# Moving four projection pieces of the second head ahead of the second token group's pieces, on the odd cores

## What was changed

On the odd cores the second head (`HEADS[1]`, head 1) gets another order of pieces, with v cut into 3, 3 and 4 blocks of 128 tokens instead of 4, 4 and 2. Its first four pieces (k of the first group, v of blocks 6 to 8, k of `XA`, v of blocks 9 to 11) need the first group and `XA` alone. They now stand in a list `intro`, behind the first four pieces of head 0 (k, v 9 to 11, k of `XA`, v 6 to 8) and ahead of the rest of head 0 (q, k, q, v). They are taken out of the work that `fill_plan` spreads over head 0's attention. VectorE's 16 normalised tiles, which stood together behind the second piece, are divided: 4 behind the second, 6 behind the fourth and 6 behind the sixth piece of `intro`. On the even cores `n_front` is 0 and the order stays as it was.

```diff
@@ pieces(h), odd cores
+            if h == HEADS[1]:
+                vs = [list(range(i, i + 3)) for i in (6, 9)] + [list(range(12, 16))]
+                seq = [("k", ks[0]), ("v", vs[0]), ("k", dict(x=XA, c0=0, n=256, dst=768, g=0)), ("v", vs[1]),
+                       ("q", qs[0]), ("k", ks[1]), ("q", qs[1]), ("v", vs[2])]
+                return [dict(h=h, kind=kind, p=p, i=i, steps=16 * len(p) if kind == "v" else 16) for i, (kind, p) in enumerate(seq)]
@@ role
+    n_front = 0 if early else 4
+    intro = head_pieces[HEADS[0]][:4] + head_pieces[HEADS[1]][:n_front] + head_pieces[HEADS[0]][4:]
     n_piece = 0
-    for h in HEADS:
-        for pc in head_pieces[h]:
-            pc["n"] = n_piece
-            n_piece += 1
+    for pc in intro + head_pieces[HEADS[1]][n_front:] + [pc for h in HEADS[2:] for pc in head_pieces[h]]:
+        pc["n"] = n_piece
+        n_piece += 1
@@ fill_plan
-            steps = [(pc, s, (128 if pc["kind"] == "v" else pc["p"]["n"])) for pc in head_pieces[HEADS[POS[h] + 1]] for s in range(pc["steps"])]
+            steps = [(pc, s, (128 if pc["kind"] == "v" else pc["p"]["n"])) for pc in head_pieces[HEADS[POS[h] + 1]] if pc["n"] >= len(intro) for s in range(pc["steps"])]
@@ attention(), TensorE and ScalarE
-            for i, pc in enumerate(head_pieces[0]):
+            for i, pc in enumerate(intro):
@@ attention(), VectorE
-            for pc in head_pieces[0][:2]:
+            beside = {1: range(0, 16)} if early else {1: range(0, 4), 3: range(4, 10), 5: range(10, 16)}
+            for i, pc in enumerate(intro):
                 evacuate(pc)
-            for d in range(16):
-                normalise("mix", len(G1) - 1, d)
-            for pc in head_pieces[0][2:]:
-                evacuate(pc)
+                for d in beside.get(i, ()):
+                    normalise("mix", len(G1) - 1, d)
```

## The computation

```python
h = x
h = h + 0.5 * swiglu(rms_norm(h, g_ffn1), w_ffn1_gu, w_ffn1_down)
u = rms_norm(h, g_mix)
z = u @ w_in                      # q, k, v of 16 heads, and 8 forget logits
# heads 0-7: chunked attention over a band of 9 chunks of 64, with a relative bias
# heads 8-15: causal attention with a forget term
h = h + concat(o_a, o_b) @ w_out
h = h + 0.5 * swiglu(rms_norm(h, g_ffn2), w_ffn2_gu, w_ffn2_down)
h = h + sigmoid(rms_norm(h, g_ple) @ w_gate) * (p @ w_proj)
out = rms_norm(h, g_final)
```

## Baseline

| quantity | before |
|---|---|
| time, median of 3 runs | 3385.76 us |
| time of the profiled execution | 3388.16 us |
| span of the profiled core (core 3) | 3387.1 us |
| spans of the odd cores | 3381.2, 3387.1, 3375.0, 3378.8 us |
| spans of the even cores | 3246.3, 3249.6, 3250.8, 3248.4 us |
| TensorE busy on core 3 | 97% of the span |
| VectorE, ScalarE busy | 32%, 17% |
| TensorE's matmuls at line 549 (q and k pieces) waiting for normalised tiles | 5.6 us, 14 times |

### One profiled run, no edit

How to read it: one execution, slowest core, us unless ns; L and a number is a source line. 1 busy time by engine, 2 the same in 40 slices (tenths; PEclk the granted TensorE clock), 3 DMA queues, 4 the chain that set the end, 5 groups by cost and what they waited for, 6 DMA issues and landing times.

```text
span 3387.1 us, 51302 instructions; the slowest of 8 cores (3246.3 to 3387.1 us)
## 1 busy us (share of the span) xinstructions
PE 3293.3 (97%) x19909; PEld 1768.5 (52%) x19909; DVE 1086.6 (32%) x1946; ACT 562.3 (17%) x1034; POOL 273.7 (8%) x521
## 2 busy tenths in 40 slices
PE   5999999999999999999999999999999999999996
PEld 1444444444456444444444446777765666666653
DVE  5312121212266303020302173555545122122175
ACT  3000000000123000000000033555531000000132
POOL 0000000000000000000000000000001011000110
PEclk9999999999999999999999999999999999999998
DMA  6544444444357445454444435444448566556674
GB/s 159 100 75 75 78 72 81 77 79 75 63 130 183 75 78 79 76 80 75 75 75 76 79 61 97 77 81 83 80 82 162 99 100 106 100 102 104 99 134 124
DMA packets 111619, 313.66 MB, mean 93 GB/s; under 512 B 18256, under 2 KB 33552, under 8 KB 111376
## 3 DMA queue, kind: packets, MB, share of 16 engines
q0 software_dynamic: 74560, 270.70, 47.7%
q1 hardware_dynamic: 36816, 39.60, 3.8%
HBM read 569.36 MB, written 11.57 MB: 172 GB/s over the span
## 4 chain that ended last, share of the span: by engine, by line
PE 94%; DVE 3%; DMA 1%; issue 1%; ACT 1%; SPq 0%; POOL 0%; DVEq 0%; ACTq 0%; POOLq 0%
PE bank L434 49%; PE bank L457 23%; PE bank L549 6%; PE bank L541 4%; PE bank L664 2%; PE bank L689 2%; PE bank L497 2%; PE bank L487 2%; PE bank L590 2%; PE bank L566 1%; DVE t1acc_l L932 1%; DMA W_l<-wg 1%; DVE X_l L944 1%; DVE H_l L990 1%; PE bank L410 0%
## 5 line engine op out<-in xcount | busy, mean ns | idle before, releaser
L457 PE MATMUL bank<-A_l,W_l 128*128 128x512 bf16 (+1 forms) x4224 | 844.1, 361 | 6.7 <-DVE H_l L990 6.2
L457 PEld LDWEIGHTS bank<-A_l,W_l 128*128 128x128 bf16 x4224 | 411.3, 98 | 437.1 <-issue 19.7
L434 PE MATMUL bank<-X_l,W_l 128*128 128x512 bf16 x2816 | 617.9, 382 | 3.7 <-DVE X_l L944 2.5
L434 PE MATMUL bank<-SX_l,W_l 128*128 128x512 bf16 x2816 | 608.8, 379 | 0.0
L990 DVE SCALAR_TENSOR_TENSOR H_l<-bank,H_l 128x512 f32<-128x512 f32 (+1 forms) x576 | 371.8, 646 | 408.3 <-PE bank L457 405.5
L970 DVE TENSOR_TENSOR A_l<-bank,t1silu_l 128x512 bf16<-128x512 f32 x176 | 121.6, 691 | 1070.9 <-PE bank L434 1068.9
L434 PE MATMUL bank<-Y_l,W_l 128*128 128x384 bf16 x2816 | 459.3, 326 | 0.4 <-DVE Y_l L944 0.4
L434 PEld LDWEIGHTS bank<-X_l,W_l 128*128 128x128 bf16 x2816 | 276.5, 98 | 346.2 <-issue 18.0
L434 PEld LDWEIGHTS bank<-SX_l,W_l 128*128 128x128 bf16 x2816 | 275.5, 98 | 332.0
L434 PEld LDWEIGHTS bank<-Y_l,W_l 128*128 128x128 bf16 x2816 | 275.4, 98 | 183.4 <-issue 1.8
L767 ACT ACTIVATE t1silu_l<-bank 128x512 f32<-128x512 f32 x176 | 105.1, 597 | 1580.7 <-PE bank L434 1580.6
(11 more groups left out here) (104 smaller groups left out, 1595.4 us busy)
## 6 DMA issues: line engine op xcount, KB each, us to landing
W_l<-gu POOLq DMA_DIRECT2D x264, 512.0 KB, 5.4
W_l<-dn POOLq DMA_DIRECT2D x132, 512.0 KB, 5.6
W_l<-wi POOLq DMA_DIRECT2D x62, 512.0 KB, 5.8
H_l<-xT SPq DMA_DIRECT2D x16, 1024.0 KB, 14.0
W_l<-wg POOLq DMA_DIRECT2D x26, 576.0 KB, 6.5
W_l<-wo POOLq DMA_DIRECT2D x26, 512.0 KB, 7.3
out<-H_l SPq DMA_DIRECT2D x8, 768.0 KB, 3.7
B_l<-s_fr SPq DMA_DIRECT2D x8, 384.0 KB, 9.1
```

The lines of the kernel that those rows point to most:

```text
L434: ins = nc.tensor.matmul(bank[b0 + half][:, 0:w], lhsT=wt[:, c * 128:(c + 1) * 128], rhs=XN[ph][:, c, a:a + w], start=c == 0, stop=c == 15)
L457: ins = nc.tensor.matmul(bk[:, 0:w], lhsT=wt[:, col:col + 128], rhs=f["a"][:, jl, a:a + w], start=jl == 0, stop=jl == nj - 1)
```

## Measured

Change in run time: -0.24%.

| quantity | before | after |
|---|---|---|
| time, median of 12 runs each, taken together | 3388.47 us | 3377.67 us |
| ratio after to before | 1 | 0.9976 (95% interval 0.9965 to 0.9987) |
| spans of the odd cores 1, 3, 5, 7, profiled execution | 3381.2, 3387.1, 3375.0, 3378.8 us | 3373.1, 3377.0, 3371.3, 3371.8 us |
| spans of the even cores, profiled execution | 3246.3 to 3250.8 us | 3247.5 to 3251.6 us |
| mean spans of cores 1, 3, 5, 7; 22 runs before (timed beside the experiments), 8 after | 3379.0, 3382.6, 3377.6, 3378.1 us | 3370.7, 3375.0, 3370.7, 3371.7 us |

The ratio leaves room for a gain between 4.4 and 11.9 us (0.0013 and 0.0035 of 3388 us). Some runs of either kernel were disturbed and count in the medians, while the ratio and the mean spans leave them out. By the mean spans the odd cores gained 8.3, 7.6, 6.9 and 6.4 us.

The account below looks back on a forecast made before the run. Odd cores set the time, TensorE bounding core 3 almost everywhere; 6.5 us back at the first head's q, k and q, less 1 us filling and 0.5 us V evacuations, nets 5 us: 3381 us, range 3375 to 3387 us.

Parts of the forecast that it names:

- the step that missed: First head's 14 attention units and V evacuations: 1 us given back for thinner filling, 0.5 us for evacuations in the new order.
- The main cause: First head's q piece, odd cores: TensorE follows VectorE's 16 normalised tiles, then the clock falls to 0.60 and 0.55.
- How much comes back: First head's q, k and q: 15.4 us before, 8.9 us needed at full rate, nearly all 6.5 us back.
- The split of the tiles: Normalising on VectorE, split around three V evacuations, ends near 2034, just as the 10.7 us of moved work ends.
- thinner filling of the first head's attention: First head's 14 attention units lose 46% of their filling work; 1 us lost to waits for exponentials.
- V evacuations in the new order: Evacuations of V under the new order of pieces: 0.5 us lost.
- the sum: Whole kernel: 6.5 us back, less 1 us for filling and 0.5 us for V evacuations, net gain 5 us, or 0.15%.
- The two wrong terms: First head's attention: 1 us for thinner filling, and 0.5 us for V evacuations in the new order.
- The other side: First head's units expose VectorE and ScalarE, V evacuations queue behind tiles: about 8 us lost against 6.5 won, near 3388 us.
- The second half of it: V evacuations queue behind the normalised tiles on VectorE, part of the about 8 us loss.

## Review

### Why the prediction was right, and the step that missed

**The main cause.** On the odd cores, which set the time, TensorE had followed VectorE tile by tile through the first head's q piece, because that piece needs the second token group's normalised tiles and all other ready work had been used up. The 16 tiles take VectorE about 10.7 us. The change puts 10.56 us of the second head's projections, which need only the first group, in front of that piece. On core 3 the first head's q, k and q pieces then took 8.65 us instead of 15.8 us, 7.1 us less. Of these, 5.4 us were the pace of the tiles, and 1.7 us the half-speed clock behind it (0.60 and 0.55 of full speed before, 1.00 after). With the new order and the new cut of v but nothing moved ahead the kernel ran at 1.0001 of the time before, so that the moving is what counts.

**How much comes back: right, and a little small.** The forecast took 15.4 us for these three pieces, 8.9 us at the rate of full speed, and 6.5 us back. From the same start 6.8 us came back. The start was taken 0.3 us late, since five matmuls of the q piece had run on tiles that were ready, and from the true one it is 7.1 us.

**The split of the tiles is half of the change.** The forecast took it as given that the normalising would end just as the moved work ends. It does, at 2034.60 against 2034.40 us, only because the tiles are divided around the V evacuations. With the pieces ahead and the tiles left together TensorE stood 5.1 us for one V evacuation, because that evacuation had to wait behind all 16 tiles on VectorE, and the time was that of the kernel before (ratio 1.0000, 0.9989 to 1.0011).

**What is given back: the step that failed.** The forecast took 1 us for thinner filling of the first head's attention and 0.5 us for V evacuations in the new order. Neither is there. In the attention units with 54% of their filling TensorE waited for no exponential but the one ahead of the first product, 2.4 us, which the kernel before has too, and it waited for no V evacuation. What takes their place is the clock, for which the sum had no term: behind that stall it fell on core 3 to 0.57 in the mean of 4 us, part of them at 1.2 GHz, which costs 1.7 us. It did so on all four odd cores in the profiled execution after the change, and on one of four before it. The price is shown by cores of one kernel. With the pieces ahead and the tiles together, core 1 kept its clock and took 23.1 us from the last v piece to the forget gate's matmul, the other three 24.8 us; and 23.1 us plus the 10.56 us moved is what the kernel before took there where its clock stayed, 33.6 to 33.8 us. With one more piece put into the stall the clock stayed at 1.00 on every odd core. That won 4.0 to 4.1 us against the kernel after, and 2.5 to 2.7 us against the kernel before on the cores whose clock had not fallen. The two wrong terms added up to 1.5 us and the one that replaced them to 1.7 us. That the net gain came out near is luck in this part. Whether the change itself makes the fall more likely is not shown: each kernel has one profiled execution, and with the order alone changed it fell on two cores of four.

**The sum.** Forecast was a net gain of 5 us and 3381 us. Up to the forget gate's matmul behind the first head the kernel won 5.3 to 5.7 us on three of the odd cores. It won 7.4 us on the fourth, where the clock fell behind the stall in both kernels, so that nothing was given back. The whole kernel ran at 0.9976 of the time before (0.9965 to 0.9987), 8 us less by its middle and 4.4 us by its near end, with a median of 3377.67 us. The 5.5 us lie within that interval. The mean spans of the four odd cores, over 22 runs before and 8 after, fell by 6.4 to 8.3 us, so that the whole gain is probably above 5.5 us, and where the rest lies is open. One profiled execution of each kernel does not place it; in these, the slowest core waited 6.2 us for gate weights near the end before and 3.2 us after, in places that the change does not touch.

**The other side did not come.** The forecast's strongest way to a loss was that TensorE would wait in every unit of the first head, and that V evacuations would queue behind the normalised tiles, about 8 us. It waited in none but the first unit, and for no V evacuation. The second half of it is real, though, and it is what the divided tiles avoid: left together, they cost the 5.1 us told above.

### What to carry to other kernels

When one engine must finish a series of tiles before TensorE can go on, count the work of TensorE that needs none of them, from the next stage too, and put as much ahead as the series lasts: here 10.56 us of work against 10.7 us of tiles turned 15.8 us into 8.65 us. Look then at what else that engine owes to the moved work, since its own order can give all of it back, as the 5.1 us wait for one V evacuation did. And look at the next short stall, because the clock may fall behind it, and then it costs more than its own length (here 2.4 us of waiting and 1.7 us of clock). Filling both places gave a ratio of 0.9960 and the first alone 0.9976; their intervals overlap, but up to the forget gate's matmul all four odd cores were 3.3 to 4.7 us shorter with both.

### What the runs showed of the hardware that was not expected

The same stall of about 2.7 us, in which TensorE waits 2.4 or 2.5 us for the first exponential on every odd core, was followed by a fall of the clock on some cores and not on others. The clock fell behind it on one of the four odd cores of the kernel before, on two of four with only the order and cut changed, on three of four with the pieces ahead and the tiles together and on all four after the change. It never fell where the stall was filled, on eight cores of two kernels. These are one execution of each kernel. Here is the fall on core 1 of the kernel before, in the view of busy time by stretch, the clock third from the end:

```profile
2046.00:2050.00 4.00, 3.25 (x9) 1.20 (x10) 0.88 (x3) 1.25 (x3) 0.00 (x0) 0.58 0.95 183
```

The clock on core 3 of the kernel before was 1.00 in the same 4 us. A fall to 0.58 or 0.57 over 4 us costs 1.7 us, and 24.8 us against 23.1 us on cores of one kernel with and without it say the same. The Trainium skill ("TensorE: Matmul & The Clock Gate", section "Part 1: The HAM clock gate (the "warmup" mystery)") says that the monitor which sets this clock runs freely and is not set by the kernel's start, so that its effect varies from run to run. By that rule a fall behind a short stall is a matter of when the stall comes. The trace is in line with it: the program of the kernel before is one and the same on its four odd cores, and the clock behind the stall was 0.58 on core 1 (2046 to 2050 us) and 1.00 on core 3. That the moment of the stall is what decided between them is not shown.
